# Two head slots instead of three at the entries of the feed-forward stages in a two-layer hybrid block plus one attention block

## The chip, the cores and the metric

The kernel runs on one core of a Trainium2 chip. The metric is the device time of one execution in microseconds (us), the median of three runs. The engines are TensorE (PE in the profile; PEld is its weight loading), VectorE (DVE), ScalarE (ACT), GpSimd (POOL), and SyncE (SP), which issues the weight loads.

## The reference, cut to what matters

256 tokens of width 1024 go through two layers of one kind and one layer of another. Each layer of the first kind is a feed-forward, a mixer, and a second feed-forward, each between a norm on the way in and a norm on the way out:

```python
for l in range(DEPTH):                                   # DEPTH = 2
    h = swiglu(rmsnorm(x, ffn1_pre_g[l]), ffn1_w_in[l], ffn1_w_out[l])
    x = x + 0.5 * rmsnorm(h, ffn1_post_g[l])
    h = hybrid_mixer(rmsnorm(x, mix_pre_g[l]), ...)
    x = x + rmsnorm(h, mix_post_g[l])
    h = swiglu(rmsnorm(x, ffn2_pre_g[l]), ffn2_w_in[l], ffn2_w_out[l])
    x = x + 0.5 * rmsnorm(h, ffn2_post_g[l])

def swiglu(u, w_in, w_out):
    gate, up = jnp.split(u @ w_in, 2, axis=-1)           # 2 x 2816 columns
    return (jax.nn.silu(gate) * up) @ w_out
```

The attention block that follows (input projection, attention, an MLP, a gated embedding) isn't touched by the change. All of it is float32.

## The kernel before

**Three products for one.** TensorE multiplies in the fp32r format. To keep float32 accuracy each operand is split into a high and a low part, and a product is three: high by high, high by low, low by high. For weights ACT copies the raw weights to `w_hi` (L724) and DVE subtracts to get `w_lo` (L1149). Activations have `u_hi` and `u_lo` (L755 on ACT, L1208 on DVE).

**Slots.** The weights come in slots of 1 MB (128 partitions x 2048 values), in a list `ORDER` that fixes the order of the loads on SP. There are three `raw` buffers for loading and a ring of three split buffers (`w_hi0` to `w_hi2`, and the same for `w_lo`). The split of slot `n + 2` is written into the place in the code where slot `n` is used; `due(n)` says which slot that is.

**Wide form.** A usual slot has 256 columns of weights and all 1024 rows. `wide_slot` makes 16 products of 512 columns (the weights stay, `u_hi` and `u_lo` of all 256 tokens stream; L1749) and 16 of 256 columns (L1751). The result is in two halves, which ACT (L827 for the gate, L841 for up) and DVE (L1295, L1283) add. The feed-forward takes gate and up of 256 columns as one pair `p`; pair 0 is the two first slots, pair 1 the two next.

**Boundaries.** Between two stages stands a norm boundary `g`: g = 1 and 4 lead into the mixers, g = 2 and 5 into the second feed-forward of a layer, g = 3 into the first feed-forward of the second layer, g = 6 into the attention block; g = 0 is the start of the kernel. At a boundary the tokens go in two halves of 128 (`tt` = 0 and 1), so that PE can work on the first half of the next stage while the second half is still in the norm. For that the first slots of the next stage are computed in **row form** by `head_slot` (L1859): here a half of the tokens is the stationary operand, and the weights stream. Slots 0 and 1 of the stage (`ENTRY[g]`, `ENTRY[g] + 1`) hold 512 columns each, that is gate 0 and up 0, over half of the rows; they need 12 products of 512 columns for a half of the tokens. A third slot, where there is one, holds 256 columns over all rows, and needs 24 products of 256 columns for a half of the tokens. Results in row form have tokens on the partitions, and are turned by PE transposes in `turn_back` (L1891) after ACT has copied them out (L764, and L772 for the third slot).

**The chain of the norm** for the second half of the tokens goes ACT (squares, L749), POOL (mean and root, L575 and L577), DVE (scale, L1194), PE (transposes, `turn`, L1838), ACT (`u_hi`, L755), DVE (`u_lo`, L1208), PE (heads of the second half, L1859). The transposes of the second half stand at a fixed place within the heads of the first half, since each engine works in the order of its own program:

```python
head_slot(g, 0, 0)                                                  # L1875
if g in THREE_HEADS:
    head_slot(g, 1, 0).then_inc(head_mm.sem, 1)
    head_slot(g, 2, 0, turn_at=4).then_inc(head_mm.sem, 1)
else:
    head_slot(g, 1, 0, turn_at=7).then_inc(head_mm.sem, 2)
for i in range(3 if g in THREE_HEADS else 2):
    head_slot(g, i, 1).then_inc(slot_used, 1)
```

`THREE_HEADS` holds the boundaries with three head slots: g = 1 to 5 before. At a feed-forward the third head slot is the gate of pair 1, so that pair 1 needs no wide gate (`plain_gate`, and the second branch of `pair_slots`). g = 6 and g = 0 have two head slots. DVE's program at a boundary (`long_boundary`) differs with it, too: with three head slots the second half of the split of slot `ENTRY[g] + 2` stands ahead of the scale of the second half of the tokens (`pre_scales(g, 1)`), with two it stands behind it.

Of the kernel before, what the change touches and what calls it, by code (L numbers as in the profile page):

```python
# [17 lines left out]
DEPTH = 2  # L18
# [61 lines left out]
    ENTRY += [_l * SLOTS + MIX0, _l * SLOTS + FFN2, (_l + 1) * SLOTS]  # L80
ENTRY += [B_UP, B_GATE]
G_UP, G_GATE = len(ENTRY) - 2, len(ENTRY) - 1
THREE_ROWS, THREE_HEADS = range(1, G_UP), range(1, G_UP - 1)
HEADSLOT = {}
for _g, _c in enumerate(ENTRY):
    for _i in range(3 if _g in THREE_HEADS else 2):
# [2247 lines left out]
```

## Time and profile before

| | |
|---|---|
| median of 3 runs | 1987.88 us (1987.42 to 1988.19) |
| profiled execution: its time, its span | 1988.31 us, 1986.5 us |
| PE busy | 1970.5 us (99%) |
| DVE busy | 1335.2 us (67%) |
| ACT busy | 997.4 us (50%) |
| POOL busy | 109.2 us (5%) |
| granted TensorE clock, mean | 0.998 of full speed |
| DMA queue of the weight loads, share of 16 engines | 53.5% |

The profiled execution spends 1.81 us outside the span (1988.31 - 1986.5). A busy PE in this profile is not PE at its peak, since matmuls are pipelined and each is shown until its modelled end; the time that a product takes from PE is the distance from its start to the start of the next one.

### The profile page before, as it was taken

To read this page: it belongs to the slowest core of one execution; us is meant where nothing else is said; L and a number is where in the kernel's file an instruction comes from. 1 tells how busy PE (TensorE), PEld (TensorE's weight loads), DVE (VectorE), ACT (ScalarE), POOL (GpSimd) and SP (SyncE) were. 2 spreads that over 40 slices of the span, in tenths; PEclk is the share of its full clock that TensorE was granted. 3 is DMA by queue.
4 is the path that set the end of the run, shared out by engine and by line. 5 is a ranking of instruction groups with operands and counts; after the bars stand their busy time and mean duration, and the time that the engine had idled before them with its cause. 6 is when DMAs were issued, how large, how long until landed. Compare 5 with 4: busy or idle time off the path is not lost.

```text
span 1986.5 us, 25964 instructions
## 1 busy us (share of the span) xinstructions
PE 1970.5 (99%) x10566; PEld 1698.2 (85%) x10566; DVE 1335.2 (67%) x1644; ACT 997.4 (50%) x1391; POOL 109.2 (5%) x211
## 2 busy tenths in 40 slices
PE   9999999999999999999999999999999999999998
PEld 7888998888888888888889888888888888978886
DVE  6756778457676674766669765576666666777665
ACT  5445465354444544544545654544444445754444
POOL 1003000000000000100310000000010101110001
PEclk9999999999999999999999999999999999999999
DMA  8565456535665556465654565456655664445552
GB/s 281 185 223 190 142 181 207 191 128 170 214 209 191 174 186 218 170 203 191 223 176 158 170 201 169 160 187 209 218 161 180 235 229 146 136 154 182 189 192 105
DMA packets 241141, 369.18 MB, mean 186 GB/s; under 512 B 6775, under 2 KB 171927, under 8 KB 241022
## 3 DMA queue, kind: packets, MB, share of 16 engines
q1 hardware_dynamic: 236000, 352.34, 53.5%
q0 software_dynamic: 4528, 14.85, 2.3%
q8 instruction: 84, 1.38, 0.3%
q10 hardware_dynamic: 494, 0.32, 0.1%
q14 instruction: 35, 0.29, 0.0%
HBM read 366.28 MB, written 1.08 MB: 185 GB/s over the span
## 4 chain that ended last, share of the span: by engine, by line
PE 98%; ACT 1%; DVE 1%; issue 0%; POOL 0%; DMA 0%; DVEq 0%; POOLq 0%; ACTq 0%
PE ps L1749 23%; PE ps L1769 22%; PE ps L2010 20%; PE ps L1751 12%; PE ps L1859 6%; PE ps L1739 2%; PE ps L1740 2%; PE ps L1738 2%; PE ps L1818 2%; PE ps L1977 1%; PE ps L1838 1%; PE ps L1949 1%; PE ps L1794 1%; PE ps L2179 1%; PE ps L1891 0%; PE ps L2137 0%
## 5 line engine op out<-in xcount | busy, mean ns | idle before, releaser
L1149 DVE TENSOR_TENSOR w_lo<-raw,w_hi 128x1024 fp32r<-128x1024 f32 x638 | 751.7, 1220 | 319.5 <-ACT w_hi L724 317.0
L724 ACT ACTIVATE w_hi<-raw 128x1024 fp32r<-128x1024 f32 x638 | 639.9, 1053 | 297.6 <-PE ps L1769 174.7
L1749 PE MATMUL ps<-u,w_hi 128*128 128x512 f32 x1968 | 470.5, 391 | 0.0
L1749 PEld LDWEIGHTS ps<-u,w_hi 128*128 128x128 f32 x1968 | 362.4, 188 | 71.7 <-issue 0.8
L1751 PEld LDWEIGHTS ps<-u,w_lo 128*128 128x128 f32 x1968 | 252.3, 191 | 9.6
L1751 PE MATMUL ps<-u,w_lo 128*128 128x256 f32 x1968 | 255.3, 283 | 0.0
L2010 PE MATMUL ps<-w_hi,u 128*128 128x512 f32 x640 | 201.5, 390 | 0.0
L2010 PEld LDWEIGHTS ps<-w_hi,u 128*128 128x128 f32 x640 | 120.2, 188 | 24.8
L1769 PE MATMUL ps<-w_hi,h_hi 128*128 128x512 f32 x448 | 138.4, 390 | 0.0
L1769 PE MATMUL ps<-w_lo,h_hi 128*128 128x512 f32 x448 | 138.1, 389 | 0.0
L1769 PE MATMUL ps<-w_hi,h_lo 128*128 128x512 f32 x448 | 137.9, 389 | 0.0
L2010 PE MATMUL ps<-w_lo,u 128*128 128x512 f32 x320 | 124.7, 390 | 0.0
L1769 PE MATMUL ps<-w_hi,u 128*128 128x512 f32 x400 | 109.7, 390 | 0.0
L2010 PE MATMUL ps<-w_hi,h_hi 128*128 128x512 f32 x256 | 99.8, 390 | 0.0
L2010 PE MATMUL ps<-w_hi,h_lo 128*128 128x512 f32 x256 | 99.6, 389 | 0.0
L2010 PE MATMUL ps<-w_lo,h_hi 128*128 128x512 f32 x256 | 99.6, 389 | 0.0
L1769 PEld LDWEIGHTS ps<-w_lo,h_hi 128*128 128x128 f32 x448 | 84.1, 188 | 17.7
L1769 PEld LDWEIGHTS ps<-w_hi,h_lo 128*128 128x128 f32 x448 | 84.1, 188 | 17.6
L1769 PEld LDWEIGHTS ps<-w_hi,h_hi 128*128 128x128 f32 x448 | 83.2, 188 | 16.5
L1738 PE MATMUL ps<-u,w_hi 128*128 128x256 f32 x304 | 88.9, 292 | 0.0
L1769 PEld LDWEIGHTS ps<-w_hi,u 128*128 128x128 f32 x400 | 74.7, 188 | 15.6 <-issue 0.3
L1740 PE MATMUL ps<-u,w_lo 128*128 128x256 f32 x304 | 86.0, 283 | 0.0
(311 smaller groups left out, 2552.6 us busy)
## 6 DMA issues: line engine op xcount, KB each, us to landing
raw<-in_w_mix_in_dram SPq DMA_DIRECT2D x112, 1024.0 KB, 5.1
raw<-in_ffn_w_in_dram SPq DMA_DIRECT2D x80, 1024.0 KB, 5.1
raw<-in_ffn_w_out_dram SPq DMA_DIRECT2D x44, 1024.0 KB, 5.0
raw<-in_w_ret_out_dram SPq DMA_DIRECT2D x16, 1024.0 KB, 5.1
raw<-in_w_up_dram SPq DMA_DIRECT2D x16, 1024.0 KB, 5.5
raw<-in_w_down_dram SPq DMA_DIRECT2D x16, 1024.0 KB, 4.9
raw<-in_w_in_dram SPq DMA_DIRECT2D x9, 1024.0 KB, 5.3
raw<-in_w_lru_out_dram SPq DMA_DIRECT2D x8, 1024.0 KB, 5.1
```

The lines of the kernel that those rows point to most:

```text
L724: A(parts(n)[0][:, part], raw[i % RAW][:, part], ACT.Copy).then_inc(heads_done, 1)
L1149: V.tensor_tensor(parts(n)[1][:, part], raw[i % RAW][:, part], parts(n)[0][:, part], ALU.subtract)\
L1738: M(dst[a], hi[:, k, c], act_hi[:, k0 + k, :], start=first and k == 0, stop=False)
L1739: M(dst[a], hi[:, k, c], act_lo[:, k0 + k, :], start=False, stop=False)
L1740: ins = M(dst[a], lo[:, k, c], act_hi[:, k0 + k, :], start=False, stop=last and k == KD - 1)
L1749: M(ps[:, bank0 + a, :], hi[:, k, P * a:P * a + P], u[:, :, k, :], start=k == 0, stop=False)
L1751: ins = M(ps[:, bank0 + a, 0:S], lo[:, k, P * a:P * a + P], u_hi[:, k, :], start=False, stop=k == KD - 1)
L1769: ins = M(ps[:, bank0 + 2 * tt + half, :], stat[:, k, tok], mov[:, i, 512 * half:512 * half + 512], start=f and a == 0, stop=e and a == 2)
L1794: ins = M(ps[:, bank0 + 2 * tt + half, :], stat[:, k0 + 2 + k, tok], mov[:, k, 512 * half:512 * half + 512], start=False, stop=k == 1 and ...
L1818: ins = M(ps[:, 4 + 2 * tt + half, :], stat[:, k0 + 4 + k, tok], mov[:, k, 512 * half:512 * half + 512], start=False, stop=k == 1 and a == 2)
L1859: ins = M(dst, stat[:, k, tok], mov[:, j, :], start=k == 0 and a == 0, stop=k == KD - 1 and a == 2)
L2010: ins = M(half_bank(e, tt), stat[:, k0 + i, tok], mov[:, i, :], start=first and i == 0 and a == 0, stop=last and i == 3 and a == 2)
```

## The change

The boundaries with three head slots become g = 1 and 4 alone, the ones into the mixers. At g = 2, 3 and 5, the entries of the feed-forwards behind a boundary, only gate 0 and up 0 stay in row form, and the gate of pair 1 becomes a usual wide slot.

```diff
-THREE_ROWS, THREE_HEADS = range(1, G_UP), range(1, G_UP - 1)
+THREE_ROWS, THREE_HEADS = range(1, G_UP), tuple(3 * _l + 1 for _l in range(DEPTH))
 HEADSLOT = {}
 for _g, _c in enumerate(ENTRY):
     for _i in range(3 if _g in THREE_HEADS else 2):
```

Everything else follows from this tuple: the branch in `enter` above, the order in DVE's `long_boundary`, `plain_gate` for pair 1, and `due`, by which the split of slot `ENTRY[g] + 5` leaves the boundary and stands in pair 1. The loads on SP and the program of POOL stay as they are.

On PE at g = 2 (layer 0, second feed-forward), around the transposes of the second half of the tokens (L1838). `lent_hi` and `lent_lo` are the weights of head slot 0, `h_hi` and `h_lo` those of head slot 1, and `w_hi1` and `w_lo1` those of the gate of pair 1. Before:

```order
L1859 MATMUL ps<-w_hi1,u 128x256 x2
L1859 MATMUL ps<-w_lo1,u 128x256
L1859 MATMUL ps<-w_hi1,u 128x256
L1838 MATMUL ps<-ident,a4 128x128 x8
L1859 MATMUL ps<-w_hi1,u 128x256
L1859 MATMUL ps<-w_lo1,u 128x256
```

and now:

```order
L1859 MATMUL ps<-h_hi,u 128x512 x2
L1859 MATMUL ps<-h_lo,u 128x512
L1859 MATMUL ps<-h_hi,u 128x512
L1838 MATMUL ps<-ident,a4 128x128 x8
L1859 MATMUL ps<-h_hi,u 128x512
L1859 MATMUL ps<-h_lo,u 128x512
L1859 MATMUL ps<-h_hi,u 128x512
L1859 MATMUL ps<-lent_hi,u 128x512
L1859 MATMUL ps<-lent_lo,u 128x512
```

The transposes stood in the middle of the third head slot, and stand now ahead of the last three products of the second one; 15 products (3 of head slot 1 and 12 of the third) that stood ahead of them are gone from there, and behind them come three products and then the second half of the tokens.

On PE at the same boundary, from the end of the heads to pair 2. Before:

```order
L1859 MATMUL ps<-w_lo1,u 128x256
L1859 MATMUL ps<-w_hi1,u 128x256
L1891 MATMUL ps<-ident,mul2 128x128 x8
L1749 MATMUL ps<-u,w_hi2 128x512 x16
L1751 MATMUL ps<-u,w_lo2 128x256 x16
L1891 MATMUL ps<-ident,act2 128x128 x4
L1749 MATMUL ps<-u,w_hi0 128x512 x16
L1751 MATMUL ps<-u,w_lo0 128x256 x16
```

and now:

```order
L1859 MATMUL ps<-h_lo,u 128x512
L1859 MATMUL ps<-h_hi,u 128x512
L1749 MATMUL ps<-u,w_hi1 128x512 x16
L1751 MATMUL ps<-u,w_lo1 128x256 x16
L1891 MATMUL ps<-ident,mul2 128x128 x8
L1749 MATMUL ps<-u,w_hi2 128x512 x16
L1751 MATMUL ps<-u,w_lo2 128x256 x16
L1749 MATMUL ps<-u,w_hi0 128x512 x16
L1751 MATMUL ps<-u,w_lo0 128x256 x16
```

A wide slot with `w_hi1` and `w_lo1` has come in ahead of the transposes of `turn_back`, and the four transposes of the third head slot (from `act2`) have gone.

On DVE at the same boundary, as a difference (- before, + now). L1186 multiplies the second half of the tokens by the gain, L1194 scales it, L1149 splits weights, L1208 makes `u_lo`:

```order
 L1178 SCALAR_TENSOR_TENSOR x<-a4,small,x 128x512 x2
 L1186 TENSOR_TENSOR a4<-x,pre_gain 128x512 x2
+L1194 TENSOR_SCALAR a4<-a4,small 128x512 x2
 L1149 TENSOR_TENSOR w_lo1<-raw0,w_hi1 128x1024
-L1194 TENSOR_SCALAR a4<-a4,small 128x512 x2
-L1208 TENSOR_TENSOR u<-ps,u 128x4x128 x2
-L1149 TENSOR_TENSOR w_lo2<-raw1,w_hi2 128x1024 x2
-L1149 TENSOR_TENSOR w_lo0<-raw2,w_hi0 128x1024 x2
-L1149 TENSOR_TENSOR w_lo1<-raw0,w_hi1 128x1024 x2
```

The scale has moved ahead of the second half of the split of `w_lo1`.

## Rows read from the trace of the kernel before

**Rows 1.** The page: share of busy time, and the chain that ended last, by engine
```profile
PE 1970.5 (99%) x10566; PEld 1698.2 (85%) x10566; DVE 1335.2 (67%) x1644; ACT 997.4 (50%) x1391; POOL 109.2 (5%) x211
...
PE 98%; ACT 1%; DVE 1%; issue 0%; POOL 0%; DMA 0%; DVEq 0%; POOLq 0%; ACTq 0%
```

**Rows 2.** PE's waits, whole span: waiting line <- awaited: us in total, times, longest
```profile
PE ps L1859 <- DVE u L1208: 2.1, 4, 1.1
PE ps L1838 <- DVE a L1194: 1.4, 2, 1.0
```

**Rows 3.** Stretches: start:end length, busy time by engine, clock, DMA share, GB/s
```profile
core 0: us, PE busy (x) PEld busy (x) DVE busy (x) ACT busy (x) POOL busy (x), PEclk, DMA share, GB/s
647.35:677.77 30.42, 30.38 (x181) 26.85 (x181) 20.31 (x27) 15.46 (x24) 4.04 (x6) 1.00 0.51 173
833.18:863.69 30.51, 30.39 (x182) 26.86 (x182) 20.23 (x27) 14.06 (x23) 4.87 (x9) 1.00 0.52 172
1467.32:1497.81 30.49, 30.37 (x182) 26.85 (x182) 20.32 (x27) 15.46 (x24) 5.65 (x9) 1.00 0.55 176
1654.37:1668.29 13.92, 12.52 (x57) 9.76 (x57) 12.01 (x16) 7.54 (x13) 2.97 (x6) 1.00 0.49 158
25.36:42.91 17.55, 17.55 (x106) 15.63 (x104) 13.87 (x18) 11.32 (x14) 0.00 (x0) 1.00 0.78 257
```

**Rows 4.** Timeline of PE at g = 2: start, us, instruction, [idle before <- releaser]
```profile
654.24 0.28 PE L1859 MATMUL ps<-w_hi,u 128*128 128x256 f32 x1
654.56 1.06 PE L1838 MATMUL ps<-ident,a 128*128 128x128 f32 x8
655.38 0.36 PE L1859 MATMUL ps<-w_hi,u 128*128 128x256 f32 x1
...
662.44 0.28 PE L1859 MATMUL ps<-w_hi,u 128*128 128x256 f32 x1
...
665.32 1.03 PE L1891 MATMUL ps<-ident,mul 128*128 128x128 f32 x8
...
671.76 0.60 PE L1891 MATMUL ps<-ident,act 128*128 128x128 f32 x4
672.12 3.90 PE L1749 MATMUL ps<-u,w_hi 128*128 128x512 f32 x16
```

**Rows 5.** Timeline of PE at g = 6, which has two head slots
```profile
1659.07 0.39 PE L1859 MATMUL ps<-h_hi,u 128*128 128x512 f32 x1
1660.43 1.09 PE L1838 MATMUL ps<-ident,a 128*128 128x128 f32 x8 [0.97 <-DVE a L1194]
1661.28 0.48 PE L1859 MATMUL ps<-h_hi,u 128*128 128x512 f32 x1
...
1662.65 0.48 PE L1859 MATMUL ps<-lent_hi,u 128*128 128x512 f32 x1 [0.43 <-DVE u L1208]
```

**Rows 6.** Timeline of POOL and DVE, second half of the tokens, g = 2 and g = 6
```profile
651.80 1.46 POOL L575 TENSOR_SCALAR small<-small 128x1 f32<-128x1 f32 x1 [2.41 <-ACT a L749]
651.96 1.22 DVE L1149 TENSOR_TENSOR w_lo<-raw,w_hi 128x1024 fp32r<-128x1024 f32 x1
...
653.93 0.88 DVE L1194 TENSOR_SCALAR a<-a,small 128x512 f32<-128x512 f32 x2 [0.75 <-POOL small L577]
...
1658.82 0.40 POOL L575 TENSOR_SCALAR small<-small 128x1 f32<-128x1 f32 x1 [2.41 <-ACT a L749]
...
1659.89 0.88 DVE L1194 TENSOR_SCALAR a<-a,small 128x512 f32<-128x512 f32 x2 [0.83 <-POOL small L577]
```

**Rows 7.** Timeline of PE, ACT and DVE at g = 0: wide gate and up of pair 1
```profile
30.03 1.28 ACT L825 ACT_TABLE_LOAD   x1
30.90 1.03 PE L1891 MATMUL ps<-ident,mul 128*128 128x128 f32 x8
31.69 3.90 PE L1749 MATMUL ps<-u,w_hi 128*128 128x512 f32 x16
34.47 0.69 DVE L1295 TENSOR_TENSOR act<-ps,act 128x512 f32<-128x512 f32 x1
37.34 3.82 PE L1749 MATMUL ps<-u,w_hi 128*128 128x512 f32 x16
```

## The prediction

> **What bounds the kernel now.** I read the page first. PE is busy for 99% of the span, and 98% of the chain that ended last is PE [rows 1]; the reader is to see that nothing else sets the time, so a microsecond of PE work taken away is one won, and a microsecond for which PE has to wait is one lost. Then the waits of PE over the whole span: only two kinds matter to the boundaries, heads that wait for `u_lo` (2.1 us in four places) and transposes that wait for the scale on DVE (1.4 us in two) [rows 2]. The wait of 1.0 us is at g = 6, and that is the boundary with two head slots [rows 5]. So the trace of before holds a model of what g = 2, 3 and 5 become: the two-head boundary g = 6 up to the end of the heads, and g = 0, where pair 1 already has a wide gate behind two head slots, from there on.
>
> **The sum by stretches.** I take each changed boundary from the first product of the heads to the first product of the up slot of pair 2, a place which both forms reach with the same work done. Before this is 30.42, 30.51 and 30.49 us at g = 2, 3 and 5, together 91.42 [rows 3]. Of the new form the heads last as at g = 6, 13.92 us, and then come a wide gate, the transposes of the heads, a wide up and the wide gate of pair 2, as at g = 0, 17.55 us [rows 3]. That is 31.47 us a place, 94.41 for three, so +2.99 us. Both models run the same branch of the code, with products of the same shapes.
>
> **The same sum by parts, to see what is in it.** Removed: the third head slot, whose second half takes 662.44 to 665.32, 2.88 us for 24 products, 0.12 each [rows 4], so 5.76 us for both halves; and its four transposes, 671.76 to 672.12, 0.36 us [rows 4]. Added: a wide slot. At g = 0 a wide slot behind transposes takes 31.69 to 37.34, 5.65 us, and the one ahead of them 25.36 to 30.90, 5.54 us [rows 3, 7]. So the work falls by 5.76 + 0.36 - 5.54 = 0.58 us a place. The wide form isn't the big saving that its name promises: it streams the same number of columns (16 x 512 + 16 x 256 against 48 x 256).
>
> What it takes away is cover. While PE does the heads of the first half, the second half is in the chain of the norm. At g = 6 the last product ahead of the transposes starts at 1659.07; at 0.235 us a product (5.64 us for the 24 from 1662.65 to the end of the stretch) PE is free at 1659.30, and the transposes start at 1660.43: 1.13 us lost [rows 3, 5]. Behind them only three products are left, from 1661.28 to about 1662.05 with the restart, and the second half of the heads starts at 1662.65: 0.60 us lost [rows 5]. Together 1.73. At g = 2 before, PE is free at 654.24 + 0.12 = 654.36 and the transposes start at 654.56, 0.20 us lost [rows 4]. The wait grows by 1.53 us, less 0.58 of work: +0.95 us, beside +1.05, +0.96 and +0.98 by the stretches. The two ways agree to 0.1 us; I take the stretches.
>
> **Is the wait at g = 6 that of the changed boundaries?** It depends on when DVE's scale comes. At g = 6 it starts 1659.89 - 1654.37 = 5.52 us after the first head product, at g = 2 before 653.93 - 647.35 = 6.58 us [rows 3, 6]. POOL's mean of squares starts at the same distance in both, 4.45 us, but takes 0.40 us at g = 6 and 1.46 us at g = 2, where a DVE split (L1149, 1.22 us) runs beside it [rows 6]. The change moves this split behind the scale, as at g = 6, so I take 5.52. If it still ran as before, the scale would come 1.06 us later; that is the upper bound. From below, the wait can't go away: the scale at 5.52 us is later than the end of 21 head products at 4.93 (1659.30 - 1654.37). Were it covered all the same, a place would win 0.58 + 0.20 = 0.78 us.
>
> On that POOL row the Trainium skill has a rule (SBUF — State Buffer, Who interferes with whom): a DVE instruction with two inputs in SBUF contends with a GpSimd instruction that reads SBUF, and the loser is blocked for the whole instruction. By this rule the long 1.46 us goes away with the split, and the trace agrees (1.46 us beside the split, 0.40 without).
>
> **Moved and added waits.** The split of slot `ENTRY[g] + 5` goes from the boundary into pair 1, between the sum of the gate and the product of the pair on DVE. Two waits are new. DVE waits for ACT's copy of the low half of the gate, with that split and pair 1's product queued behind it; ACT waits for DVE's sum before SiLU, with the low half of up queued behind. PE waits for the sum before the gate of pair 2. All of it stands in the same order at g = 0, where PE is busy for 17.55 of 17.55 us [rows 3], so I cost it at nothing. The cover there: the sum ends at 34.47 + 0.69 = 35.16, and PE reaches the gate of pair 2 at 37.34, a slack of 2.18 us [rows 7]. ACT's table load (1.28 us) is done at g = 0 before the transposes that it would otherwise follow [rows 7]; even behind them it would fit. Raw buffers come free a few us later, since a split is later; at g = 0 the same order holds without a wait of PE at a DMA share of 0.78, and the changed places have 0.51 to 0.55 [rows 3].
>
> **Result.** The profiled execution takes 1988.31 us; with +2.99 it would be 1991.3. The median of the runs lies 0.43 us under the profiled one, so on the median the forecast is 1987.88 + 2.99 = 1990.9 us, slower by 0.15%. What a measurement of this kernel can tell from no change is about 0.2%, 4.0 us, so the forecast is "no difference", close to the edge at 1991.9. Its own spread is 0.3 us a place, from 1990.0 to 1991.8.
>
> **Rivals.**
> - *POOL stays slow (the other side: clearly slower).* The mean of squares for the second half of the tokens still takes 1.46 us, and the transposes start 1.06 us later still, at three places +3.2 us: 1994.1. It decides as soon as the scale is over 0.3 us a place later than at g = 6. For it speaks that g = 2 had just that before; against it that the split which ran beside it is moved, and g = 6's 0.40 us [rows 6]. Chance 0.07.
> - *The new chain through the gate is late.* From 2.18 us more than at g = 0 on, each further microsecond is one of PE. With 1 us a place the time is 1993.9. Nothing in the rows speaks for it but that g = 0 has no norm before it. Chance 0.04.
> - *The cover is enough.* The wait does not come, and the smaller work shows: 3 x -0.78 = -2.3 us, 1985.5. Against it is the 5.52 us against 4.93. Chance 0.07, of which 0.03 lies below the edge of 1983.9 with a spread of 0.5 us a place.
> - *The clock falls in the wait.* At g = 6 the granted clock is 1.00, the level of 2.4 GHz, across both waits [rows 3], so the trace speaks against it. If it did fall to 1.2 GHz, at most the second half of the heads, 5.64 us [rows 3, 5], would take twice as long: 3 x 5.64 = 16.9 us more, 2007.8. Chance 0.03. The Trainium skill says (TensorE: Matmul & The Clock Gate, What's actually happening) that the array is throttled by default and activity releases it; by that rule a boundary with more idle is the worse one, but the trace shows no fall at g = 6, and the row decides.
>
> **How the numbers follow.** The forecast has 0.79, of which 0.08 lies beyond the edge of 1991.9. Slower by over 0.2%: 0.08 + 0.07 + 0.04 + 0.03 = 0.22. Faster: 0.03. Same: 0.71 + 0.04 = 0.75. The range takes in the case that one place of the three has cover enough (1.00 + 0.78 = 1.8 us less, 1989.1) and POOL slow at two places (2 x 1.06 = 2.1 us more, 1993.0): 1989.1 to 1993.0.
>
> **What would show it.** In the profile after, PE should have three more waits for L1194 of about 1 us each, and three more for L1208 of about 0.4 us each; POOL's L575 of the second half should take 0.40 us at g = 2, 3 and 5; the three stretches should be 31.5 us long; and the rest of the span should keep its length. I am wrong if PE waits for L1295 at pair 2, if L575 still takes 1.4 us, if the scale comes at another distance than 5.5 us from the first head product, or if the granted clock drops behind the wait.

## The result and the profile after

The changed kernel takes 1990.95 us, the median of 22 runs (1989.97 to 1991.32), against 1987.83 us for the kernel before (22 runs, 1986.86 to 1988.28). The ratio is 1.0015, with a 95% interval from 1.0010 to 1.0021: slower by 3.1 us. The forecast was 1990.9, with a range from 1989.1 to 1993.0. A second set of 11 runs on another occasion (e8, below) has a median of 1990.95 us again.

The profiled execution of after takes 1990.58 us, of which 1988.8 us are span. The page first, the lines that answer to [rows 1]:

```profile
PE 1968.5 (99%) x10506; PEld 1692.9 (85%) x10506; DVE 1336.6 (67%) x1647; ACT 997.6 (50%) x1388; POOL 104.6 (5%) x211
...
PE 96%; DVE 1%; ACT 1%; POOL 1%; issue 1%; DMA 0%; DVEq 0%; POOLq 0%; ACTq 0%
```

PE has 60 products fewer and is busy for 2.0 us less, and yet the span is 2.3 us longer. The chain shows it in coarse steps: PE's share falls from 98% to 96%, and POOL, which had 0%, has 1%. Time has gone from PE's work to the engines for which PE waits. Which waits those are is told by the waits of PE over the whole span (waiting line <- awaited: us in total, times, longest), beside [rows 2]:

```profile
PE ps L1838 <- DVE a L1194: 4.4, 5, 1.0
PE ps L1859 <- DVE u L1208: 3.4, 7, 1.1
PE ps L2106 <- DMA a<-in_ffn_pre_g_dram: 2.9, 1, 2.9
```

The transposes wait for the scale five times instead of twice, the heads for `u_lo` seven times instead of four. Three waits more of each kind, 3.0 and 1.3 us more: one of each kind for each of the three changed boundaries. No other line of the kernel has come into this list. The third line is the load at the start of the kernel (2.3 us before), which differs from one execution to the next.

The stretches that answer to the first three of [rows 3], again from the first product of the heads to the first product of the up slot of pair 2:

```profile
core 0: us, PE busy (x) PEld busy (x) DVE busy (x) ACT busy (x) POOL busy (x), PEclk, DMA share, GB/s
647.11:678.53 31.42, 30.01 (x162) 25.37 (x162) 21.21 (x28) 15.54 (x23) 2.98 (x6) 1.00 0.50 167
833.94:865.41 31.47, 30.04 (x162) 25.37 (x162) 21.21 (x28) 14.26 (x22) 3.71 (x9) 1.00 0.53 168
1469.02:1500.47 31.45, 30.02 (x161) 25.37 (x161) 21.22 (x28) 15.53 (x23) 4.50 (x9) 1.00 0.53 170
```

Together 94.34 us against 91.42, so +2.92. What lies between the stretches keeps its length: 678.53 to 833.94 is 155.41 us (677.77 to 833.18 before: 155.41), and 865.41 to 1469.02 is 603.61 (603.63). What the change adds lies inside the three boundaries: there PE's busy time falls from 91.14 to 90.07 us, and its idle time grows from 0.28 to 4.27 us. Ahead of the first stretch this execution is 0.24 us shorter than that of before, and behind the last one 0.36 us (488.33 against 488.69); so the two spans differ by 2.92 - 0.60 = 2.3 us, and 0.87 of the 2.0 us by which PE is less busy lie ahead of the first boundary. That is one execution of each kernel; the medians differ by 3.1. The granted clock is 1.00 in all three stretches, the level of 2.4 GHz.

Now the inside of one of them, the chain of the second half of the tokens at g = 2 (start, us, engine, instruction, [idle before <- releaser]), beside [rows 4 to 6]:

```profile
647.11 0.45 PE L1859 MATMUL ps<-lent_hi,u 128*128 128x512 f32 x1
...
650.51 1.29 DVE L1186 TENSOR_TENSOR a<-x,pre_gain 128x512 f32<-128x512 f32 x2
...
651.55 0.41 POOL L575 TENSOR_SCALAR small<-small 128x1 f32<-128x1 f32 x1 [2.41 <-ACT a L749]
...
652.63 0.88 DVE L1194 TENSOR_SCALAR a<-a,small 128x512 f32<-128x512 f32 x2 [0.83 <-POOL small L577]
653.17 1.09 PE L1838 MATMUL ps<-ident,a 128*128 128x128 f32 x8 [0.98 <-DVE a L1194]
...
655.39 0.47 PE L1859 MATMUL ps<-lent_hi,u 128*128 128x512 f32 x1 [0.43 <-DVE u L1208]
```

The scale starts 652.63 - 647.11 = 5.52 us after the first head product, 1.06 us sooner than before (6.58), since POOL's L575 takes 0.41 us instead of 1.46. It is sooner, and PE still waits: with two head slots it has work for only 4.9 us there, where it had 7.0. At g = 3 and 5 the transposes start 6.06 us after the first head product too, as at g = 2 (653.17 - 647.11).

And the rest of the stretch, from the end of the heads, beside [rows 7]:

```profile
660.99 3.79 PE L1749 MATMUL ps<-u,w_hi 128*128 128x512 f32 x16
...
666.53 1.04 PE L1891 MATMUL ps<-ident,mul 128*128 128x128 f32 x8
667.32 3.89 PE L1749 MATMUL ps<-u,w_hi 128*128 128x512 f32 x16
670.10 0.68 DVE L1295 TENSOR_TENSOR act<-ps,act 128x512 f32<-128x512 f32 x1
672.96 3.82 PE L1749 MATMUL ps<-u,w_hi 128*128 128x512 f32 x16
```

PE goes through it without a wait. DVE's sum of the gate ends at 670.10 + 0.68 = 670.78, and PE reaches the gate of pair 2, which needs it, at 672.96: a slack of 2.18 us.

### The profile page after: what moved, and what is told of

It reads as the page before. It is cut to its first block, busy times and chain, and to the rows that moved or that the text cites. A ratio compares the mean times of both kernels' runs of the same rounds, so it can differ in the third digit from the quotient of the medians.

```text
span 1988.8 us, 25835 instructions
## 1 busy us (share of the span) xinstructions
PE 1968.5 (99%) x10506; PEld 1692.9 (85%) x10506; DVE 1336.6 (67%) x1647; ACT 997.6 (50%) x1388; POOL 104.6 (5%) x211
## 3 DMA queue, kind: packets, MB, share of 16 engines
HBM read 366.28 MB, written 1.08 MB: 185 GB/s over the span
## 4 chain that ended last, share of the span: by engine, by line
PE 96%; DVE 1%; ACT 1%; POOL 1%; issue 1%; DMA 0%; DVEq 0%; POOLq 0%; ACTq 0%
PE ps L1749 23%; PE ps L1769 22%; PE ps L2010 20%; PE ps L1751 12%; PE ps L1859 4%; PE ps L1739 2%; PE ps L1740 2%; PE ps L1738 2%; PE ps L1818 2%; PE ps L1977 1%; PE ps L1949 1%; PE ps L1794 1%; PE ps L1838 1%; PE ps L2179 1%; PE ps L1891 0%
## 5 line engine op out<-in xcount | busy, mean ns | idle before, releaser
L1149 DVE TENSOR_TENSOR w_lo<-raw,w_hi 128x1024 fp32r<-128x1024 f32 x638 | 751.8, 1220 | 303.6 <-ACT w_hi L724 300.9
L1749 PE MATMUL ps<-u,w_hi 128*128 128x512 f32 x2016 | 481.6, 391 | 0.0
L1749 PEld LDWEIGHTS ps<-u,w_hi 128*128 128x128 f32 x2016 | 371.4, 188 | 73.5 <-issue 0.8
L1751 PEld LDWEIGHTS ps<-u,w_lo 128*128 128x128 f32 x2016 | 258.5, 191 | 9.8
L1751 PE MATMUL ps<-u,w_lo 128*128 128x256 f32 x2016 | 261.5, 283 | 0.0
L1740 PE MATMUL ps<-u,w_lo 128*128 128x256 f32 x304 | 86.0, 283 | 0.0
```

Source lines behind the costliest of these rows:

```text
L1149: V.tensor_tensor(parts(n)[1][:, part], raw[i % RAW][:, part], parts(n)[0][:, part], ALU.subtract)\
L1740: ins = M(dst[a], lo[:, k, c], act_hi[:, k0 + k, :], start=False, stop=last and k == KD - 1)
L1749: M(ps[:, bank0 + a, :], hi[:, k, P * a:P * a + P], u[:, :, k, :], start=k == 0, stop=False)
L1751: ins = M(ps[:, bank0 + a, 0:S], lo[:, k, P * a:P * a + P], u_hi[:, k, :], start=False, stop=k == KD - 1)
```

## The experiments

Times are medians; "before" is the kernel before on the same chip and occasion (1988.30, 1987.83 and 1987.72 us). Line numbers of the experiments can be off by some from those of before, since the edits add or remove lines; L1839 and L1195 of e2 and e3 are L1838 and L1194.

The theory is this: each changed boundary costs about 1 us, and that is a sum of two large terms, less work on PE and more wait for the norm's chain, which the third head slot had covered. The rivals: the cost is in something common to the kernel (buffers, the order of the splits); or it is the split that has moved; or it is the wide gate.

**One boundary alone (e1), and the change once more (e8).**

```diff
-THREE_ROWS, THREE_HEADS = range(1, G_UP), range(1, G_UP - 1)
+THREE_ROWS, THREE_HEADS = range(1, G_UP), (1, 3, 4, 5)
```

> Only g = 2 (layer 0, second feed-forward) has two head slots; g = 1, 3, 4 and 5 keep three. Theory (cover): each changed boundary costs by itself, about 1 us, because TensorE waits for the norm of the second half of the tokens. Then the time is 1987.8 + 1.0 = 1988.8 us, the stretch at g = 2 is 31.4 us long and those at g = 3 and 5 are 30.5 as before. Rival (one place only): the 3.1 us come mostly from one of the three places; then it is 1987.8 or 1990.9.

> The changed kernel unaltered, beside the others on this chip. All theories: 3.1 us more than before, 1991.4 if before is 1988.3; granted clock 1.00 at the three boundaries.

e1 takes 1989.25 us, +0.95 (ratio 1.0005, interval 0.9996 to 1.0014, which by itself is no difference). The trace is sharper than the time; its stretches at g = 2 and at g = 3:

```profile
647.43:678.87 31.44, 30.00 (x161) 25.35 (x161) 21.20 (x28) 15.56 (x23) 2.98 (x6) 1.00 0.53 167
834.29:864.70 30.41, 30.37 (x181) 26.84 (x181) 20.22 (x27) 14.08 (x23) 4.78 (x9) 1.00 0.51 173
```

The boundary with the change is 31.44 us long, the one without it 30.41 (30.51 before). The cost is local: one place changed alone costs 1.0 us, a third of what the three cost together. e8 takes 1990.95 us, +3.12 (ratio 1.0015, interval 1.0006 to 1.0024).

**The chain of the norm shortened, in after (e2) and in before (e3).** At g = 2, 3 and 5 the second half of the tokens is scaled with the root of the first half, so the scale doesn't wait for POOL.

```diff
-                dve.wait_ge(pre_scale.sem, pre_scale.at(g, tt + 1))
+                col = 0 if g in (2, 3, 5) else tt
+                dve.wait_ge(pre_scale.sem, pre_scale.at(g, col + 1))
...
-    V.tensor_scalar(rescaled[:, tt, halves(q)], rescaled[:, tt, halves(q)], pre_rs[:, tt:tt + 1], None,
+    V.tensor_scalar(rescaled[:, tt, halves(q)], rescaled[:, tt, halves(q)], pre_rs[:, col:col + 1], None,
```

> The changed kernel, but at g = 2, 3 and 5 the second half of the tokens is scaled with the root of the first half, so that VectorE doesn't wait for the mean and root of GpSimd (it leaves out the norm of the second half at these three places). All products and the wide gates stay. Theory (cover): the scale starts about 4.7 us after the first head product instead of 5.5, the wait of TensorE ahead of the transposes falls from 1.0 to 0.2 to 0.3 us a place, the wait for u_lo of 0.4 stays: 1991.0 - 2.3 = 1988.6 us. Rival (the wide gate and its chain cost the time): no change, 1991.0 us.

> The kernel before with the same edit (it leaves out the norm of the second half at g = 2, 3 and 5). Theory (cover): with three head slots the transposes wait only 0.2 to 0.3 us, so at most 0.75 us is to be won: 1987.1 us. Rival: if the chain of the norm set the time there too in a way that the idle columns don't show, as much is won as with two head slots, 2.3 us: 1985.5.

e2 takes 1988.99 us: +0.69 against before, so 2.4 us less than after's +3.1. e3 takes 1987.67, -0.63. Neither can be told from before by its ratio alone (1.0004, 0.9995 to 1.0013; 0.9996, 0.9987 to 1.0005), but both are where they were expected, and the stretches at g = 2 bear them out. In e2:

```profile
647.02:677.70 30.68, 30.04 (x161) 25.36 (x161) 21.21 (x28) 15.36 (x23) 4.45 (x6) 1.00 0.52 171
```

and in e3:

```profile
647.15:677.35 30.20, 30.20 (x182) 26.83 (x182) 20.22 (x27) 15.46 (x24) 4.72 (x6) 1.00 0.52 174
```

The same edit gives 31.42 - 30.68 = 0.74 us to the form with two head slots, and 30.42 - 30.20 = 0.22 us to the form with three. So it is the chain that costs, and it costs the shorter cover more. In e3 PE is busy for 30.20 of 30.20 us: this is the work of the form with three, with no wait in it. In e2 two waits are left, the second of them behind the transposes (timeline at g = 2):

```profile
652.16 1.09 PE L1839 MATMUL ps<-ident,a 128*128 128x128 f32 x8
...
654.52 0.47 PE L1860 MATMUL ps<-lent_hi,u 128*128 128x512 f32 x1 [0.56 <-DVE u L1209]
```

The transposes start 652.16 - 647.02 = 5.14 us after the first head product, 0.21 later than PE is free (4.93). From the transposes to the next half of the heads it is 2.36 us, in which there is work for 1.62 (after has 655.39 - 653.17 = 2.22 us there, with 0.60 of wait as at g = 6 in before, so 1.62 of work): 0.74 us of wait. Without both, e2's stretch would be 30.68 - 0.95 = 29.73 us. That is the work of the form with two heads.

**The split back ahead of the scale (e4, and e11 for a second look).** In after, DVE splits the second half of `w_lo` of slot `ENTRY[g] + 2` ahead of the scale at g = 2, 3 and 5, as before's order has it.

```diff
-                if g in THREE_HEADS:
+                if g != 6:
                     rest(n + 2, 1)
                 pre_scales(g, 1)
-                if g not in THREE_HEADS:
+                if g == 6:
                     rest(n + 2, 1)
```

> The changed kernel, but at g = 2, 3 and 5 VectorE does the second half of the weight split ahead of the scale, as the three-head boundaries did. Theory (GpSimd is blocked while VectorE runs a subtraction of two operands in the on-chip memory): the mean of squares takes 1.46 us instead of 0.40 and the scale comes 6.6 us after the first head product; each place loses 0.9 to 1.06 us more: 1993.7 to 1994.1 us. Rival (only VectorE's own order counts, GpSimd runs at 0.40): the scale waits for the end of the split alone, 0.4 us a place: 1992.2 us.

> The kernel e4_after_split_first once more, for a second profiled execution: which of its three waits of 2.1 us lets the granted clock fall. If the fall at g = 2 belongs to what the engine did ahead of that place, g = 2 shows 0.50 behind the wait again and a stretch of 33.5 us, and g = 3 and 5 show 1.00 and 32.5 us. If it falls by chance of where the wait lies in time, another place or none shows it: then g = 2 takes 32.5 us. Time 1995.7 in the first case.

e4 takes 1995.67 us, +7.4 against before (ratio 1.0037, interval 1.0024 to 1.0049) and +4.2 against after, where about 3 was expected. The chain at g = 2:

```profile
651.43 1.54 POOL L575 TENSOR_SCALAR small<-small 128x1 f32<-128x1 f32 x1 [2.41 <-ACT a L749]
651.58 1.23 DVE L1149 TENSOR_TENSOR w_lo<-raw,w_hi 128x1024 fp32r<-128x1024 f32 x1
...
653.64 0.89 DVE L1194 TENSOR_SCALAR a<-a,small 128x512 f32<-128x512 f32 x2 [0.83 <-POOL small L577]
654.18 1.38 PE L1838 MATMUL ps<-ident,a 128*128 128x128 f32 x8 [2.14 <-DVE a L1194]
```

With the split beside it POOL's L575 takes 1.54 us again, the scale comes 6.66 us after the first head product (653.64 - 646.98), and PE waits for 2.14 us. That is the mechanism that was expected, at its expected price. The stretches show what came on top, at g = 2 and at g = 3:

```profile
646.98:680.48 33.50, 31.36 (x162) 26.64 (x161) 21.40 (x28) 15.66 (x23) 4.12 (x6) 0.95 0.47 157
835.89:868.43 32.54, 30.07 (x161) 25.36 (x161) 21.30 (x28) 14.28 (x22) 4.86 (x9) 1.00 0.49 162
```

At g = 3 and 5 the stretch is 1.07 and 1.08 us longer than in after, as the wait says. At g = 2 it is 2.08 us longer, and the granted clock there is 0.95. In slices of one microsecond:

```profile
653.00:654.00 1.00, 0.00 (x0) 0.00 (x0) 0.36 (x1) 0.12 (x1) 0.95 (x2) 1.00 0.13 17
654.00:655.00 1.00, 0.82 (x7) 0.82 (x8) 0.52 (x2) 0.13 (x1) 0.24 (x1) 0.92 0.87 213
655.00:656.00 1.00, 1.00 (x5) 0.90 (x4) 0.50 (x1) 0.87 (x2) 0.53 (x1) 0.50 1.09 387
656.00:657.00 1.00, 1.00 (x3) 0.73 (x3) 0.97 (x3) 0.26 (x2) 0.00 (x0) 0.50 1.03 360
657.00:658.00 1.00, 1.00 (x4) 0.74 (x3) 1.00 (x2) 1.00 (x2) 0.00 (x0) 0.50 1.07 370
658.00:659.00 1.00, 1.00 (x5) 0.81 (x4) 1.00 (x2) 1.00 (x2) 0.00 (x0) 0.87 1.06 430
```

Behind the idle time the clock falls to 0.50, the level of 1.2 GHz, for some three microseconds; head products start 0.43 us apart there instead of 0.23, and the first product of the second half shows no wait for `u_lo` in front of it:

```profile
656.21 0.63 PE L1859 MATMUL ps<-h_hi,u 128*128 128x512 f32 x1
656.64 0.63 PE L1859 MATMUL ps<-lent_hi,u 128*128 128x512 f32 x1
```

It costs 33.50 - 32.54 = 0.96 us net, less than the fall itself, since the wait for `u_lo`, which PE would have had anyway (0.37 us at g = 3), goes into it. So e4's miss of a microsecond is the clock at one place.

e11 is the same kernel, and its second execution has the fall at the same place: 33.48 us at g = 2 with a clock of 0.95, 32.43 us at g = 3 and at g = 5 with 1.00. Its time is 1994.33 us, one run. That speaks against chance from run to run, though with two executions only. It remains open whether what PE does ahead of the place decides, or the time of the wait: the transposes start 654.18 us after the start of the span in e4 and 654.03 us in e11, so the two executions don't tell these apart. The wait at g = 2 was also the longest of the three in both, 2.14 us against 2.11 twice in e4 and 2.05 and 2.03 in e11. Here are the stretches at g = 2 and g = 3:

```profile
646.83:680.31 33.48, 31.34 (x162) 26.58 (x161) 21.36 (x28) 15.65 (x23) 4.11 (x6) 0.95 0.48 157
835.72:868.15 32.43, 30.01 (x161) 25.36 (x161) 21.30 (x28) 14.26 (x22) 4.77 (x9) 1.00 0.49 163
```

**The scale first, with three head slots (e5), and with PE's half of the edit (e9).** If the scale behind the split costs the form with three slots 0.2 us a place, it should win by the other order. In e5 the split is moved on DVE alone:

```diff
-                if g in THREE_HEADS:
-                    rest(n + 2, 1)
                 pre_scales(g, 1)
-                if g not in THREE_HEADS:
-                    rest(n + 2, 1)
+                rest(n + 2, 1)
```

e9 has the edit on PE as well, in `head_slot`:

```diff
+                    if k == turn_at:
+                        turn(g, 1)
                     if j % (len(ks) // 2) == 0:
                         split_part(n, j // (len(ks) // 2))
                     if k % 4 == 0:
                         pe.wait_ge(u_ready.sem, u_ready.at(g, 2 * tt + k // 4 + 1))
-                    if k == turn_at:
-                        turn(g, 1)
```

> The kernel before with three head slots at g = 1 to 5, but with the order on VectorE that the two-head boundaries have: the scale of the second half ahead of the second half of the weight split; on TensorE the transposes stand ahead of the wait for that split. Theory (cover): GpSimd's mean takes 0.4 instead of 1.5 us, the scale comes 5.5 instead of 6.6 us after the first head product, and the 0.2 to 0.3 us that TensorE loses ahead of the transposes at each of five places goes away: 1.1 us less than before, 1987.2 if before is 1988.3. Rival (the split is late for the third head slot now): TensorE waits for w_lo at the third slot, same or slower than before.

> The kernel before, five boundaries g = 1 to 5 with three head slots: the scale of the second half stands ahead of the split of w_lo on DVE (as in e5_before_scale_first), and this time PE's program has the other half of that edit too: the eight transposes stand ahead of the wait for the second half of w_lo of the third head slot. The kernel that ran as e5_before_scale_first held the DVE half alone, and its trace shows PE waiting 0.4 us for w_lo with the transposes behind that wait. Theory (the time that DVE's order costs is only what PE's order makes of it): scale at 5.5 us after the first head product, w_lo ready at 7.5 us, PE free for the transposes at 7.0 us and busy with them for 0.85 us, so neither wait is left; the 0.20 us that each boundary loses ahead of its transposes goes, 5 x 0.20 = 1.0 us: 1986.9 against 1987.9. Rival (the late split is a loss whatever PE does, since later splits and buffers move with it): as e5, +2.2: 1990.0.

e5 takes 1989.99 us, +2.2 (ratio 1.0011, interval 1.0002 to 1.0020): a miss of the theory, and on the side of its rival. The kernel that ran held DVE's half alone, with PE's program as before, and its trace at g = 2 shows what that does:

```profile
652.52 0.88 DVE L1194 TENSOR_SCALAR a<-a,small 128x512 f32<-128x512 f32 x2 [0.83 <-POOL small L577]
653.32 1.22 DVE L1149 TENSOR_TENSOR w_lo<-raw,w_hi 128x1024 fp32r<-128x1024 f32 x1
654.59 1.09 PE L1835 MATMUL ps<-ident,a 128*128 128x128 f32 x8 [0.40 <-DVE w_lo L1149]
```

The scale is early, at 5.52 us. But PE's order has the wait for the second half of `w_lo` ahead of the transposes, and that half is ready at 653.32 + 1.22 = 654.54 now. The transposes could have started, and stand behind a wait for something that they don't need: 7.59 us after the first head product, against 7.21 before. At five places, 0.38 us each would be 1.9 of the 2.2 us.

e9 takes 1986.86 us, -0.86 (ratio 0.9995, interval 0.9986 to 1.0004), where -1.0 was expected. The interval includes no change at all (1.0); the stretches are the better witness, and those at g = 2, 3 and 5 have no wait left:

```profile
646.66:676.84 30.18, 30.18 (x182) 26.83 (x181) 20.32 (x27) 15.45 (x24) 2.98 (x6) 1.00 0.54 174
832.23:862.45 30.22, 30.22 (x181) 26.86 (x181) 20.23 (x27) 14.05 (x23) 3.72 (x9) 1.00 0.56 174
1465.88:1496.07 30.19, 30.19 (x181) 26.82 (x181) 20.31 (x27) 15.46 (x24) 4.50 (x9) 1.00 0.56 178
```

They are 0.24 to 0.30 us shorter than before, as short as that of e3 at g = 2, where the scale doesn't wait for the chain.

**The change turned round: a third head slot at g = 6 (e6), and together with the above (e7, e10).** If two head slots are too little cover, the boundary that had two from the start should win by a third.

```diff
-THREE_ROWS, THREE_HEADS = range(1, G_UP), range(1, G_UP - 1)
+THREE_ROWS, THREE_HEADS = range(1, G_UP), range(1, G_UP)
...
-            column_slot(B_IN + 2, bank(2), u_hi, u_lo)
             turn_back(G_UP - 1, (0, 1))
+            turn_back(G_UP - 1, (2,), 2)
```

(The split of slot `B_IN + 5` moves from the stage to the boundary, too.)

> The reverse of the change, at the one boundary that the change left alone: the kernel before with a third head slot at g = 6 too (slot B_IN + 2 in row form instead of a column slot). Theory (cover): the waits of 1.0 and 0.4 us at g = 6 go away; heads, turning and the slot take 18.0 + 0.8 + 0.4 = 19.2 us instead of 20.5: 1.2 us less than before, 1987.1 if before is 1988.3. Rival (row form has no use as cover, only its products count): 0.0 to 0.3 us more than before.

> e5_before_scale_first and e6_before_third_at6 together: a third head slot at all of g = 1 to 6, and the scale first. Theory: both gains add, 2.3 us less than before, 1986.0 if before is 1988.3, and TensorE waits at none of these boundaries ahead of the transposes. Rival: with the scale first the split is late at g = 6, 1987.1.

> The same with a third head slot at g = 6 as well (as in e6_before_third_at6, which took 1.44 us off). Theory: the two edits add, -1.0 - 1.4 = -2.4: 1985.5, with no wait for the scale left at any boundary. Rival: as e7_before_both, +1.1: 1989.

e6 takes 1986.39 us, -1.44 (ratio 0.9993, interval 0.9984 to 1.0002). The wait of 1.0 us for the scale at g = 6 is gone from PE's waits, and so is one for `u_lo`. The time alone can't be told from before, but the stretch from the first head product to the end of `turn_back`, with the work of the third slot in it, is 20.47 us in before and 19.19 us in e6:

```profile
1654.37:1674.84 20.47, 19.07 (x114) 16.30 (x113) 12.01 (x16) 8.73 (x15) 2.97 (x6) 1.00 0.64 205
1654.06:1673.25 19.19, 19.15 (x117) 16.92 (x117) 12.10 (x16) 9.34 (x17) 4.03 (x6) 1.00 0.64 212
```

e7 has e6's edit and DVE's half of the other one, and takes 1988.96 us, +1.13 (ratio 1.0007, interval 0.9998 to 1.0016), where -2.3 was expected. That is a miss, too: the 2.2 us that e5 loses less the 1.4 that e6 wins would be +0.7, and with three slots at g = 6 PE waits for `w_lo` ahead of the transposes at six places (2.4 us) instead of five (1.9 us). e10 has PE's half as well. It takes 1985.46 us, -2.26 (ratio 0.9989, interval 0.9980 to 0.9998), where -2.4 was expected: the two edits add. PE at g = 2 in e10 (the scale is L1193 here, the transposes L1832):

```profile
651.10 0.41 POOL L575 TENSOR_SCALAR small<-small 128x1 f32<-128x1 f32 x1 [2.41 <-ACT a L749]
...
652.17 0.88 DVE L1193 TENSOR_SCALAR a<-a,small 128x512 f32<-128x512 f32 x2 [0.83 <-POOL small L577]
652.97 1.22 DVE L1148 TENSOR_TENSOR w_lo<-raw,w_hi 128x1024 fp32r<-128x1024 f32 x1
653.66 1.03 PE L1832 MATMUL ps<-ident,a 128*128 128x128 f32 x8
```

The transposes start 7.01 us after the first head product (646.65), as soon as PE is free. One wait for the scale is left in PE's list, against what was expected: 0.5 us at the boundary behind g = 6, inside the attention block, which no run changed. This version is the fastest of all that ran, 2.3 us below before and, with each taken against before on its own occasion, 5.4 us below after.

## Why the prediction was right

**What bounds the kernel** holds: inside the three stretches PE's busy time fell by 1.07 us, its idle time grew by 3.99 us, and the difference is the +2.92 us of the stretches.

**The sum by stretches** was +2.99 and is +2.92. Its two models held each for itself. The heads take 660.99 - 647.11 = 13.88 us, where g = 6 had 13.92, and from there to the up slot of pair 2 it is 678.53 - 660.99 = 17.54 us, where g = 0 had 17.55. The forecast of 1990.9 is off by 0.05 us, while the kernel's runs differ among each other by 1.35 us, so that it is so near is luck. The prediction also took 4.0 us as the least that can be told from no change; with 22 runs of each kernel, an interval of 1.0010 to 1.0021 tells 3.1 us from it.

**The sum by parts** gave nearly the right total, +0.95 us a place, with both terms a little too large. The work was to fall by 0.58 us a place; e3 and e2 show 30.20 for the old form and 29.73 for the new one, so 0.47. The wait was to grow by 1.53, from 0.20 to 1.73; the runs show 30.42 - 30.20 = 0.22 before and 31.42 - 29.73 = 1.69 after, so 1.47. All four numbers are those of g = 2, and the sum is +1.00 there.

**Whether g = 6's wait is that of the changed boundaries** rested on the scale coming at 5.52 us, and it comes at 5.52. It rested in turn on POOL's L575 taking 0.40 us once the split is moved: 0.41. e4 shows that this was the right reason: with the split back in its place L575 takes 1.54 us and the scale comes at 6.66. The rule of the Trainium skill (SBUF — State Buffer, Who interferes with whom) that was weighed there has held in each order with the scale behind POOL's root: 1.46 and 1.54 us beside the split, 0.41 without. Even the 0.41 us isn't free of DVE: L575 starts at 651.55 in after, while DVE is in L1186, which has two inputs in SBUF as well, until 651.80, and ends 0.16 us behind it; L575 of the first half, at 648.20, takes 0.29 us. The same section of the Trainium skill says that a `tensor_scalar` on DVE can contend with GpSimd as well, when its operands let it use both ports. The runs agree in that e2's L575 takes 1.07 us beside the scale alone, and e3's 2.21 us beside split and scale; that the scale uses both ports is not shown. At g = 2, e2 first and then e3:

```profile
651.47 1.07 POOL L575 TENSOR_SCALAR small<-small 128x1 f32<-128x1 f32 x1 [2.42 <-ACT a L749]
651.63 0.88 DVE L1195 TENSOR_SCALAR a<-a,small 128x512 f32<-128x512 f32 x2
...
651.59 2.21 POOL L575 TENSOR_SCALAR small<-small 128x1 f32<-128x1 f32 x1 [2.42 <-ACT a L749]
651.75 1.22 DVE L1149 TENSOR_TENSOR w_lo<-raw,w_hi 128x1024 fp32r<-128x1024 f32 x1
652.88 0.88 DVE L1195 TENSOR_SCALAR a<-a,small 128x512 f32<-128x512 f32 x2
```

In e2 and e3 the scale doesn't wait for that L575, so the delay costs them nothing. Here, in [rows 6] and in e4, L575 starts 0.15 to 0.16 us ahead of DVE's split or scale and is still the one that takes longer; DVE is in L1186 at that moment, so L575 isn't ahead of all of DVE's work.

**The moved splits and the new waits** were costed at nothing, and cost nothing: the slack at the gate of pair 2 is 2.18 us, as at g = 0, and PE's list of waits has no new line.

**The rivals.** That POOL stays slow did not happen, and e4 shows what it would have cost: 1.07 us a place where the prediction had 1.06, and at one of three places another microsecond for the clock. That the cover is enough did not happen. That the clock falls in the wait did not happen in after, at 1.0 us of wait; but e4 and e11 show that the mechanism is real at 2.14 us of wait, at one place of three. No run has a wait of a length between 1.1 and 2.0 us at these boundaries. The prediction's bound for its price, 5.64 us a place, was far too high: where it was seen the fall lasted some three microseconds and not the whole second half of the heads, and it cost 0.96 us. The rule of the Trainium skill on the clock that the prediction cited (TensorE: Matmul & The Clock Gate, What's actually happening) agrees with e4 and e11 in that the lower level came behind idle time. That more idle makes a boundary the worse one, as the prediction concluded from it, doesn't say which wait brings the fall: at g = 3 and 5, with 2.03 to 2.11 us, none came.

**What the prediction did not see** is that the opposite of the change wins. The same reading of rows 3 to 6 that made two head slots 1.0 us dearer at g = 2, 3 and 5 says that a third one at g = 6 is worth about as much (e6, -1.44 us, and -1.28 in the stretch), and that before's own order of split and scale leaves 0.2 us a place (e9, whose stretches show it and whose time alone doesn't, and e10).

## What to carry to other kernels

Work that PE does while other engines are in a chain also hides that chain: an edit that takes such work away must be charged with the wait that it uncovers, and a boundary of the same form elsewhere in the trace can give that wait, here to a few hundredths of a microsecond. When a producer's order is changed on one engine, look at the waits of its consumer too: in e5 an earlier scale became a loss, because the consumer's program had another wait ahead of it, and with that wait moved (e9) the loss was gone. Where a change loses for a reason that is understood, try its reverse at the places that had the changed form all along.

## What the runs showed of the hardware

- The granted clock fell to 0.50 behind a wait of 2.14 us at g = 2, in both executions that were profiled (e4, e11), and not behind waits of 2.03 to 2.11 us at g = 3 and g = 5. Behind the four waits of 0.98 to 1.00 us in after it did not fall. What is different at g = 2 isn't settled: the heads ahead of the wait are the same products at the same distances, and the wait is 0.03 us or more longer.
- POOL's L575 for the second half of the tokens, on 128 x 1 values, starts while DVE is in L1186 (two inputs in SBUF). It takes 0.40 to 0.41 us where DVE is idle after that, 1.07 where two scales of 128 x 512 follow (float32, one input and a scalar for each partition; e2), 1.46 to 1.54 where a split of 128 x 1024 follows, and 2.21 where a split and the scales follow (e3). It ends 0.03 to 0.16 us after DVE's last instruction beside it does, however small it is itself.
